# Modulation vector on one NeuronCore: products and row sums on VectorE instead of TensorE

## The chip, the cores and the metric

One Trainium2 chip; the kernel runs on 1 of its NeuronCores. The metric is the device time of one execution in microseconds (us). The engines are TensorE (PE, its weight loads PEld), VectorE (DVE), ScalarE (ACT), GpSimd (POOL) and SyncE (SP), each with its own instruction queue, served in order; they synchronise by semaphores.

## The reference

Two transformer blocks, one after the other, on x of 256 x 1024 in f32. The first has sparse attention (NSA) beside a gated linear recurrence (HGRN2) and a mixture of 32 experts. The second is modulated by a condition vector `c` and has differential attention, a state-space branch and another mixture of 32 experts. What the change concerns is the modulation vector of the second block, a product of one row of 1024 with a matrix of 1024 x 6144 (24 MB of weights):

```python
c_act = jax.nn.silu(c)                      # 1 x 1024
mod = c_act @ w_ada[l] + b_ada[l]           # 1 x 6144
sh1, sc1, g1, sh2, sc2, g2 = jnp.split(mod, 6, axis=-1)
h = _modulate(_rmsnorm(x, norm1_g[l]), sh1, sc1)    # h * (1 + sc1) + sh1
...
x = x + g1[:, None, :] * mix
```

It depends on `c` alone, so it can be computed at any time before the second block. The first block, beside which it is computed, begins with `h = rmsnorm(x)` and `proj = h @ w_in` (1024 x 5400); then come the two mixers, two branch projections, gates, `w_out`, a second norm, the router and the experts.

## The kernel before

All weights come in units of up to 128 partitions x 4096 f32 (2 MB) through a ring of RING = 6 slots. SP issues unit k (`load_unit`, L199) once k - 5 earlier units have been released (`units_used`); a unit is released by a semaphore increment behind its last use, which for the projections and the modulation stands behind ScalarE's copy out of PSUM. Stage one has 27 units: 11 of `w_in`, 12 of `w_ada_2`, then the branch and output projections. The list goes on with the units of the first mixture, of which four are issued by the stage's own SP program.

The order of work in dense stage one is written out by hand as a string of words, ORDER. Every engine walks the same string (`follow`) and runs those words for which it has a function, so the string fixes the order of each engine's queue. The words are:

- F0 to F21: halves of the `w_in` projections, 16 (or 32 shorter) matmuls each. F(2u) and F(2u+1) share a unit. ScalarE copies the result out of PSUM.
- A0 to A11: the modulation, 512 of its 6144 columns each. TensorE multiplies `cwide` (the activated c, each element repeated 32 times) with a unit, 8 row groups x 4 column groups = 64 matmuls (L766); ScalarE copies 128x128 to `modrow` (L624).
- Hpre, H0 to H8, Ho, Hgate, Ht: the recurrence, by levels. In a level VectorE makes operands (L478, L479), then exponents for the next level (L446, L447), which ScalarE exponentiates (L656); TensorE multiplies (L812); VectorE masks and adds the product (L494, L495), which the next H on TensorE waits for.
- Nrope, Nqk, Nkv, Ncmp, Nkc, Nsc, Npc: rotary step on POOL, transposes, and the compressed branch of the attention.
- M0 to M3 and Q0 to Q3: scores and softmax, then transposed probabilities times values. M(n) on VectorE includes the maximum, a wait for ScalarE's exponentials and the scaling.
- Bh0, Bh1, Nout, Bn: the branch projections, the merge and the output projection.

F and A results share two PSUM slots (banks 6 and 7) in turn: the m-th entry of the list FILL (all F and A in their order) waits on TensorE until ScalarE has made m - 2 copies (`s_pev`), and ScalarE makes them in ORDER's order. `junk` is a 128x1024 scratch tile, free until POOL writes `kdup` into it; `lvl` holds the level masks. After stage one come the norm and the router of the first mixture, and then its loop over experts (L1253, L1284), fed by the same ring.

Of the kernel before, what the change touches and what calls it, by code (L numbers as in the profile page):

```python
# [80 lines left out]
def bass_block_pair(nc, A, out):  # L81

    top = ExitStack()
    with top:
# [61 lines left out]
        for w in ORDER.split():  # L146
# [156 lines left out]
        cwide = sbuf(p1, "cwide", [128, KC, 32])  # L303
# [90 lines left out]
        with nc.Block() as block:  # L394
# [39 lines left out]
            def _(v):  # L434
# [317 lines left out]
            def _(pe):  # L752
                nt = nc.tensor
                def Ada(j):

                    m = kept(f"A{j}")
# [1347 lines left out]
```

## Time and profile before

| what | value |
|---|---|
| median of 3 runs | 2094.87 us (2092.41 to 2097.0) |
| the profiled execution's own time | 2097.9 us |
| its span, first to last instruction | 2096.0 us |
| mean granted TensorE clock | 0.895 |
| busy share PE / DVE / ACT / POOL | 81% / 23% / 12% / 5% |
| HBM read over the span | 685.47 MB, 328 GB/s |
| dense stage one, first instruction to X in SBUF | 0 to 354 us |
| norm and router | 354 to 394 us |
| first mixture of experts begins | 393.8 us |

The page is one execution taken by the hardware profiler. Its first part gives each engine's busy time; a busy PE is an average over stages with different limits. Its second part cuts the span into 40 slices and shows, in tenths, how busy the engines and the 16 DMA engines were. The timeline view lists one engine's instructions in order with the idle time before each and what ended it; a run of equal instructions is merged into one row with its count.

### The profile page before, as it was taken

What the parts mean: (1) busy time and instruction counts of PE and PEld (TensorE: products, weight loads), DVE (VectorE), ACT (ScalarE), POOL (GpSimd) and SP (SyncE); (2) the same over time, 40 slices, a digit from 0 to 9 for tenths busy, and PEclk for the clock granted to TensorE, in tenths of its full rate; (3) what the DMA queues carried; (4) which work ended last, traced back from release to release, by engine and by line L of the source; (5) the groups of instructions that cost most, each with busy time, mean ns of one, the idle gap of its engine ahead of it and who ended that gap; (6) DMA issues with size and microseconds to landing.
All of it is one profiled execution on the core that took longest, in us unless ns stands there. A gap on an engine that the chain in (4) does not pass through costs nothing. (4 is left out here: it accounts for less than half of the span.)

```text
span 2096.0 us, 21448 instructions
## 1 busy us (share of the span) xinstructions
PE 1698.7 (81%) x8738; PEld 781.1 (37%) x8738; DVE 488.9 (23%) x733; ACT 247.7 (12%) x426; POOL 110.2 (5%) x262
## 2 busy tenths in 40 slices
PE   6998887656666666497649999999999999999996
PEld 5655653412222222174423333333333333333332
DVE  2622202211110011457551111111111111111113
ACT  2123311100000000113110000000000000000001
POOL 0020000592000000000000000000000000000000
PEclk9999888788888787788778999999999999999998
DMA  9544364599999999722233999999999999999994
GB/s 337 196 159 161 127 260 129 243 421 422 422 422 422 422 422 422 257 93 81 81 140 149 410 428 429 417 424 411 408 427 414 428 430 416 424 410 408 429 419 197
DMA packets 100724, 687.16 MB, mean 328 GB/s; under 512 B 17879, under 2 KB 19080, under 8 KB 51240
## 3 DMA queue, kind: packets, MB, share of 16 engines
q1 hardware_dynamic: 96066, 679.12, 78.9%
q10 hardware_dynamic: 4614, 7.43, 1.1%
q8 instruction: 31, 0.51, 0.1%
q14 instruction: 13, 0.11, 0.0%
HBM read 685.47 MB, written 1.05 MB: 328 GB/s over the span
## 5 line engine op out<-in xcount | busy, mean ns | idle before, releaser
L1257 PE MATMUL ps<-ring,hT 128*64 128x512 f32 x2048 | 465.8, 617 | 0.3 <-DMA ring<-in_w_dram 0.3
L1284 PE MATMUL ps<-ring,m_hidT 128*64 128x512 f32 (+1 forms) x1536 | 308.1, 656 | 56.3 <-DMA ring<-in_w_down_dram 31.4
L1257 PEld LDWEIGHTS ps<-ring,hT 128*64 128x64 f32 x2048 | 150.4, 142 | 316.3 <-issue 316.2
L1253 PE MATMUL ps<-ring,hT 128*32 128x512 f32 x1024 | 161.4, 789 | 109.4 <-DMA ring<-in_w_up_dram 67.2
L1284 PEld LDWEIGHTS ps<-ring,m_hidT 128*64 128x64 f32 (+1 forms) x1536 | 94.5, 138 | 253.5 <-issue 231.0
L1355 DVE TENSOR_SCALAR Wp<-ps 128x1024 f32<-128x1024 f32 x16 | 19.6, 1225 | 484.2 <-PE ps L1257 484.2
L1253 PEld LDWEIGHTS ps<-ring,hT 128*32 128x32 f32 x1024 | 41.7, 140 | 227.4 <-issue 180.5
L791 PE MATMUL ps<-ring,hT 128*128 128x512 f32 (+1 forms) x288 | 121.8, 576 | 0.0
L1211 PEld LDWEIGHTS ps<-m_Pm,hn 128*128 128x128 f32 x832 | 98.4, 198 | 27.7 <-issue 19.9
L1211 PE MATMUL ps<-m_Pm,hn 128*128 128x128 f32 x832 | 103.3, 284 | 6.1 <-DVE m_Pm L1203 6.1
L1367 DVE COPY hT<-ps 128x512 f32<-128x512 f32 x24 | 16.6, 692 | 379.8 <-PE ps L1284 379.8
L1293 PE MATMUL ps<-hT,m_GT 128*128 128x512 f32 x192 | 88.1, 601 | 20.3 <-ACT hT L1315 20.3
L1307 ACT ACTIVATE m_sg<-Wp 128x1024 f32<-128x1024 f32 x16 | 16.9, 1058 | 583.8 <-DVE Wp L1355 583.8
L791 PEld LDWEIGHTS ps<-ring,hT 128*128 128x128 f32 x288 | 53.8, 192 | 56.6 <-issue 54.8
L1351 DVE TENSOR_TENSOR m_hid<-m_sg,ps 128x512 f32<-128x512 f32 x8 | 8.5, 1057 | 246.2 <-PE ps L1253 246.2
L1293 PEld LDWEIGHTS ps<-hT,m_GT 128*128 128x128 f32 x192 | 34.5, 189 | 76.1 <-ACT hT L1315 41.7
L1240 PE MATMUL ps<-b1s,pick 32*128 32x512 f32 x128 | 61.7, 622 | 1.2 <-ACT hT L1217 1.2
L1217 ACT ACTIVATE hT<-ps 128x512 f32<-128x512 f32 x52 | 28.2, 594 | 235.3 <-PE ps L1211 235.3
L1315 ACT ACTIVATE hT<-ps 128x512 f32<-128x512 f32 x24 | 14.3, 597 | 342.6 <-PE ps L1284 342.6
L1370 DVE TENSOR_TENSOR Wp<-Wp,ps 128x1024 f32<-128x1024 f32 x32 | 39.1, 1221 | 41.4 <-PE ps L1293 41.4
L766 PE MATMUL ps<-ring,cwide 128*32 128x128 f32 x768 | 29.7, 319 | 22.8 <-DMA ring<-in_w_ada_dram 17.7
L284 PE MATMUL ps<-CS,hn 128*128 128x128 f32 x64 | 14.0, 393 | 41.2 <-DVE hn L277 32.0
(403 smaller groups left out, 1419.3 us busy)
## 6 DMA issues: line engine op xcount, KB each, us to landing
ring<-in_w_dram SPq DMA_DIRECT2D x192, 2048.0 KB, 14.0
ring<-in_w_gate_dram SPq DMA_DIRECT2D x32, 2048.0 KB, 19.3
ring<-in_w_up_dram SPq DMA_DIRECT2D x32, 2048.0 KB, 20.9
ring<-in_w_down_dram SPq DMA_DIRECT2D x32, 2048.0 KB, 20.4
ring<-in_w_in_dram SPq DMA_DIRECT2D x14, 2048.0 KB, 14.6
ring<-in_w_ada_dram SPq DMA_DIRECT2D x12, 2048.0 KB, 10.1
ring<-in_w_out_dram SPq DMA_DIRECT2D x4, 2048.0 KB, 9.8
ring<-in_w_br_hg_dram SPq DMA_DIRECT2D x1, 2048.0 KB, 7.8
```

The source lines that it names most:

```text
L766: ins = nt.matmul(ps[32 * g:32 * g + 32, 6 + m % 2, 0:128], cwide[:, t, :], w[:, t, 128 * g:128 * g + 128], start=t == 0, stop=t == KC - 1 ...
L791: ins = nt.matmul(ps[:, 6 + m % 2, 0:width], hT[:, t, h * 128:h * 128 + 128], w[:, t, :], start=t == 0, stop=t == KC - 1)
L1211: ins = nc.tensor.matmul(ps[:, A0 + t // 4, (t % 4) * 128:(t % 4) * 128 + 128], hn[:, i, t, :], Pm[:, i, :], start=i == 0, stop=i == NT - 1)
L1217: ins = nc.scalar.activation(xgT[:, 4 * b:4 * b + 4, :].rearrange("p t c -> p (t c)"), ps[:, A0 + b, :], ACT.Copy)
L1240: nt.matmul(ps[:, b, :], pick[:], b1s[:, 512 * b:512 * b + 512], start=True, stop=False, skip_group_check=True)
L1253: ins = nt.matmul(ps[r, u // 2, :], xgT[:, 4 * HALVES[u] + t, r], w[:, c:c + 512], start=u % 2 == 0 and t == 0, stop=u % 2 == 1 and t == 3 ...
L1257: ins = nt.matmul(ps[64 * e:64 * e + 64, b, :], xgT[:, 2 * u + t, 64 * e:64 * e + 64], w[:, c:c + 512], start=False, stop=u == 3 and t == ...
L1284: ins = nt.matmul(ps[r, C0 + h, :], hidT[:, n * u + t, r], w[:, c:c + 512], start=u == 0 and t == 0, stop=n * u + t == FT - 1, tile_positi ...
L1293: ins = nt.matmul(ps[:, (A0, C0)[i] + h, :], GT[:, i, :], y[:, 512 * h:512 * h + 512], start=True, stop=True)
L1307: na.activation(sg[:], gm, ACT.Sigmoid, scale=1.702).then_inc(act1, 1)
L1355: nv.tensor_scalar(gm, ps[:, 0:2, :].rearrange("p b c -> p (b c)"), 7.0, None, ALU.min).then_inc(clip, 1)
L1370: nv.tensor_tensor(acc[:, i, :], acc[:, i, :], ps[:, b:b + 2, :].rearrange("p b c -> p (b c)"), ALU.add).then_inc(sm_, 1)
```

## The change

The 12 modulation units get two words each. A(j) is now VectorE's: `tensor_scalar`, then seven `scalar_tensor_tensor`, over 128x512, multiply each of the unit's 8 row groups by its element of c per partition and add them up in `partial(j)`. B(j) is TensorE's and ScalarE's: 4 matmuls with a matrix of ones add the 128 partitions, and ScalarE copies the result and releases the unit. Partial sums alternate between two buffers: A(j) waits until B(j-2) is done on TensorE. For j < 5 the buffers lie in `junk`, so POOL's rotary work now also waits for B4; later they are a new tile `part` and the first 512 columns of `lvl`. POOL's copy that made `cwide` goes.

ORDER is dealt anew: F0 comes first, A0 to A11 are spread from the start to F20, and no modulation word is left between Bh1 and Bn. The units are loaded in the order of the words A and even F (TURNS). Bh0 on TensorE now waits for the last copy of FILL (that of B11) and no longer for F21's.

```diff
-        ORDER = "A0 A1 F0 F1 Hpre F2 F3 H0 F4 H1 F5 H2 F6 H3 F7 H4 F8 H5 F9 H6 Nrope F10 H7 F11 H8 Nqk F12 Ho Nkv F13 A2 Gate Hgate " \
-                "Ncmp Ht F14 Nkc F15 Nsc A3 F16 Npc M0 F17 SigH Q0 A4 M1 F18 Q1 M2 F19 A5 Q2 A6 M3 F20 F21 Bh0 SigN Q3 Bh1 A7 Nout A8 A9 A10 A11 Bn"
-        FILL = [w for w in ORDER.split() if w[0] in "FA" and w[1].isdigit()]
+        ORDER = "F0 A0 A1 F1 B0 B1 A2 Hpre F2 B2 F3 H0 F4 H1 F5 H2 F6 A3 H3 F7 H4 B3 F8 A4 H5 F9 H6 B4 Nrope F10 A5 H7 F11 H8 B5 Nqk " \
+                "F12 Ho Nkv A6 F13 Gate Hgate B6 Ncmp Ht F14 A7 Nkc F15 Nsc B7 F16 Npc M0 A8 F17 SigH Q0 B8 M1 F18 A9 Q1 M2 F19 B9 " \
+                "Q2 M3 F20 A10 A11 F21 B10 B11 Bh0 SigN Q3 Bh1 Nout Bn"
+        FILL = [w for w in ORDER.split() if w[0] in "FB" and w[1].isdigit()]
+        TURNS = [w.replace("A", "B") for w in ORDER.split() if w == "Bh0" or w[1].isdigit() and (w[0] == "A" or w[0] == "F" and int(w[1:]) % 2 == 0)]
...
-        cwide = sbuf(p1, "cwide", [128, KC, 32])
+        part = sbuf(p1, "part", [128, 512])
...
+        def partial(j):
+
+            if j < 5:
+                return junk[:, 512 * (j % 2):512 * (j % 2) + 512]
+            return part[:] if j % 2 else lvl[:, 0:512]
...
-                g.wait_ge(s_ca, 1)
-                ng.tensor_copy(cwide[:], bc(cv[:].rearrange("p (t c) -> p t c", c=1), [128, KC, 32])).then_inc(s_cw, 1)
                 g.wait_ge(s_cst, 16)
                 g.wait_ge(s_pev, kept("F9"))
+                g.wait_ge(s_proj, kept("B4"))
...
+                def Ada(j):
+                    v.wait_ge(s_ca, 1)
+                    k, out_ = PLACE[f"B{j}"], partial(j)
+                    w = unit(k)
+                    unit_arrived(v, k)
+                    if j >= 2:
+                        v.wait_ge(s_proj, kept(f"B{j - 2}"))
+                    for t in range(KC):
+                        if t == 0:
+                            ins = nv.tensor_scalar(out_, w[:, t, :], cv[:, t:t + 1], None, ALU.mult)
+                        else:
+                            ins = nv.scalar_tensor_tensor(out=out_, in0=w[:, t, :], scalar=cv[:, t:t + 1], in1=out_, op0=ALU.mult, op1=ALU.add)
+                        if t < KC - 1:
+                            link(ins)
+                    ins.then_inc(s_cw, 1)
...
-                    m = kept(f"A{j}")
-                    unit_arrived(pe, PLACE[f"A{j}"])
-                    pe.wait_ge(s_cw, 1)
-                    if m > kept("F21"):
-                        pe.wait_ge(b_hm, 2)
+                    m = kept(f"B{j}")
+                    pe.wait_ge(s_cst, 16)
+                    pe.wait_ge(s_cw, j + 1)
                     if m > 2:
                         pe.wait_ge(s_pev, m - 2)
-                    w = unit(PLACE[f"A{j}"])
-                    for t in range(KC):
-                        for g in range(4):
-                            ins = nt.matmul(ps[32 * g:32 * g + 32, 6 + m % 2, 0:128], cwide[:, t, :], w[:, t, 128 * g:128 * g + 128],
-                                            start=t == 0, stop=t == KC - 1, tile_position=(0, 32 * g), skip_group_check=True)
+                    for g in range(4):
+                        ins = nt.matmul(ps[32 * g:32 * g + 32, 6 + m % 2, 0:128], K("ones")[:, 0:32], partial(j)[:, 128 * g:128 * g + 128],
+                                        start=True, stop=True, tile_position=(0, 32 * g), skip_group_check=True)
                     ins.then_inc(s_proj, 1)
...
-                    pe.wait_ge(s_pev, kept("F21"))
+                    pe.wait_ge(s_pev, len(FILL))
```

## Rows read from the trace of the kernel before

**Rows 1.** Page, 40 slices: busy tenths of the DMA engines

```profile
DMA  9544364599999999722233999999999999999994
```

**Rows 2.** Table of stretches; its last columns: granted clock, DMA share, GB/s

```profile
340.00:394.00 54.00, 32.34 (x130) 23.16 (x132) 18.72 (x51) 9.11 (x17) 7.14 (x29) 0.72 0.38 120
```

**Rows 3.** Page, groups: what, count | busy us, mean ns | idle before

```profile
L766 PE MATMUL ps<-ring,cwide 128*32 128x128 f32 x768 | 29.7, 319 | 22.8 <-DMA ring<-in_w_ada_dram 17.7
```

**Rows 4.** Groups of VectorE by form, columns as in rows 3

```profile
L1362 DVE SCALAR_TENSOR_TENSOR m_hid<-junk,Wp 128x1024 f32<-128x1024 f32 x16 | 30.8, 1927 | 2.2
...
L495 DVE TENSOR_TENSOR W<-W 128x512 f32<-128x512 f32 x14 | 9.8, 697 | 0.5
...
L1682 DVE SCALAR_TENSOR_TENSOR X<-X,st,grow 128x1024 f32<-128x1024 f32 x2 | 2.5, 1282 | 0.0
```

**Rows 5.** Timeline of VectorE: start us, duration us, [idle before]; levels

```profile
67.48 0.69 DVE L494 TENSOR_TENSOR W<-ps,lvl 128x512 f32<-128x512 f32 x1 [4.22 <-PE ps L812]
68.21 0.69 DVE L495 TENSOR_TENSOR W<-W 128x512 f32<-128x512 f32 x1
...
76.14 0.69 DVE L494 TENSOR_TENSOR W<-ps,lvl 128x512 f32<-128x512 f32 x1 [3.13 <-PE ps L812]
```

**Rows 6.** Timeline of TensorE, end of the modulation units

```profile
287.91 1.95 PE L766 MATMUL ps<-ring,cwide 128*32 128x128 f32 x64 [1.51 <-DVE mrg L593]
...
302.77 16.86 PE L961 MATMUL ps<-ring,grow 128*128 128x512 f32 x32 [0.46 <-ACT modrow L624]
```

**Rows 7.** Timeline of TensorE, start of the kernel

```profile
15.88 3.64 PE L766 MATMUL ps<-ring,cwide 128*32 128x128 f32 x64 [15.88 <-DMA ring<-in_w_ada_dram]
21.30 3.64 PE L766 MATMUL ps<-ring,cwide 128*32 128x128 f32 x64 [1.78 <-DMA ring<-in_w_ada_dram]
...
28.13 27.86 PE L797 MATMUL ps<-hT,ring 128*128 128x256 f32 x128 [0.89 <-ACT modrow L624]
56.77 2.02 PE L812 MATMUL ps<-hqT,W 128*128 128x128 f32 x16 [0.78 <-ACT hqT L638]
```

**Rows 8.** Timeline of VectorE, then of ScalarE, start of the kernel

```profile
11.40 3.74 DVE L272 SCALAR_TENSOR_TENSOR hn<-X,st,grow 128x1024 f32<-128x1024 f32 x2
43.01 0.17 DVE L452 TENSOR_TENSOR W<-W 128x4 f32<-128x4 f32 x1 [27.86 <-ACT W L645]
...
51.65 0.58 ACT L638 ACTIVATE hqT<-ps 128x512 f32<-128x512 f32 x1
```

**Rows 9.** Timeline of TensorE, levels

```profile
75.94 7.03 PE L791 MATMUL ps<-ring,hT 128*128 128x512 f32 x16
...
102.58 1.95 PE L812 MATMUL ps<-mrg 128*128 128x128 f32 x16
```

**Rows 10.** Timeline of POOL, then of TensorE, rotary step

```profile
103.33 0.77 POOL L387 TENSOR_TENSOR W<-qkv,CS 128x64 f32<-128x64 f32 x1 [93.69 <-ACT qkv L636]
...
123.28 0.66 PE L845 MATMUL ps<-CS,qkv 128*128 128x128 f32 x4 [2.34 <-POOL hn L431]
```

**Rows 11.** Timeline of VectorE, then of TensorE, compression

```profile
140.28 1.96 DVE L525 TENSOR_TENSOR hn<-W 128x240 f32<-128x240 f32 x4
...
143.71 1.95 PE L766 MATMUL ps<-ring,cwide 128*32 128x128 f32 x64
...
151.30 1.09 PE L836 MATMUL ps<-CS,W 128*128 128x128 f32 x8 [1.76 <-DVE W L516]
```

**Rows 12.** Timeline of TensorE, before Q2

```profile
228.57 1.97 PE L916 MATMUL ps<-CS,hn 128*128 128x128 f32 x16 [2.06 <-DVE hn L588]
```

**Rows 13.** Timeline of TensorE, then of VectorE, from M3 to Bh0

```profile
242.33 2.82 PE L901 MATMUL ps<-X 64*128 64x128 f32 x32
...
259.85 7.11 PE L935 MATMUL ps<-ring,W 128*128 128x512 f32 x16 [0.78 <-ACT mrg L636]
...
254.61 2.29 DVE L588 TENSOR_TENSOR hn<-hn,W 128x2048 f32<-128x2048 f32 x1
```

**Rows 14.** Table of stretches, behind the modulation units

```profile
303.00:308.00 5.00, 5.00 (x6) 1.93 (x7) 0.00 (x0) 0.00 (x0) 0.00 (x0) 0.50 1.03 426
```

More of the change, by code:

```diff
@@ L140, in bass_block_pair @@
                [(C_MRG + 512 * j, C_MRG + 512 * (j + 1)) for j in (2, 3, 0, 1)]
-        ORDER = "A0 A1 F0 F1 Hpre F2 F3 H0 F4 H1 F5 H2 F6 H3 F7 H4 F8 H5 F9 H6 Nrope F10 H7 F11 H8 Nqk F12 Ho Nkv F13 A2 Gate Hgate " \
-                "Ncmp Ht F14 Nkc F15 Nsc A3 F16 Npc M0 F17 SigH Q0 A4 M1 F18 Q1 M2 F19 A5 Q2 A6 M3 F20 F21 Bh0 SigN Q3 Bh1 A7 Nout A8 A9 A10 A11 Bn"
-        FILL = [w for w in ORDER.split() if w[0] in "FA" and w[1].isdigit()]
+        ORDER = "F0 A0 A1 F1 B0 B1 A2 Hpre F2 B2 F3 H0 F4 H1 F5 H2 F6 A3 H3 F7 H4 B3 F8 A4 H5 F9 H6 B4 Nrope F10 A5 H7 F11 H8 B5 Nqk " \
[3 more added lines that the diff above has]
+        TURNS = [w.replace("A", "B") for w in ORDER.split() if w == "Bh0" or w[1].isdigit() and (w[0] == "A" or w[0] == "F" and int(w[1:]) % 2 == 0)]
         PLACE = {}
-        for w in ORDER.split():
+        for w in TURNS:
             if w == "Bh0":
@@ L149, in bass_block_pair @@
                 units += rows(A["w_br_hg"], 0, 4, 4)
-            elif w not in FILL:
-                continue
-            elif w[0] == "A":
+            elif w[0] == "B":
                 PLACE[w] = len(units)
                 units += cols(A["w_ada_2"], 512 * int(w[1:]), 512 * (int(w[1:]) + 1))
-            elif int(w[1:]) % 2 == 0:
+            else:
                 PLACE[w] = PLACE[f"F{int(w[1:]) + 1}"] = len(units)
@@ L158, in bass_block_pair @@
                 units += cols(A["w_in"], c0, c1)
+        given = [PLACE[w] for w in FILL if w[0] == "B" or int(w[1:]) % 2]
+        assert given == sorted(given)
         def kept(w):
@@ L606, in Bn @@
                                          ALU.add).then_inc(b_x, 1)
-                follow(dict(Hpre=Hpre, H=H, Ho=Ho, Hgate=Hgate, Nkv=Nkv, Ncmp=Ncmp, Nsc=Nsc, M=M, Bh=Bh, Bn=Bn))
+                follow(dict(A=Ada, Hpre=Hpre, H=H, Ho=Ho, Hgate=Hgate, Nkv=Nkv, Ncmp=Ncmp, Nsc=Nsc, M=M, Bh=Bh, Bn=Bn))
             @block.scalar
@@ L746, in Bn @@
                                       ACT.Copy).then_inc(b_tk, 1)
-                follow(dict(F=F, A=Ada, Hpre=Hpre, H=H, Ho=Ho, Gate=Gate, SigH=SigH, SigN=SigN, Nqk=Nqk, Nkv=Nkv, Nkc=Nkc, Nsc=Nsc,
+                follow(dict(F=F, B=Ada, Hpre=Hpre, H=H, Ho=Ho, Gate=Gate, SigH=SigH, SigN=SigN, Nqk=Nqk, Nkv=Nkv, Nkc=Nkc, Nsc=Nsc,
                             Npc=Npc, Ht=Ht, M=M, Q=Q, Nout=Nout, Bn=Bn))
@@ L754, in Ada @@
                 def Ada(j):
[L756 to L760 removed]
+                    m = kept(f"B{j}")
+                    pe.wait_ge(s_cst, 16)
+                    pe.wait_ge(s_cw, j + 1)
                     if m > 2:
                         pe.wait_ge(s_pev, m - 2)
[L763 to L767 removed]
+                    for g in range(4):
+                        ins = nt.matmul(ps[32 * g:32 * g + 32, 6 + m % 2, 0:128], K("ones")[:, 0:32], partial(j)[:, 128 * g:128 * g + 128],
+                                        start=True, stop=True, tile_position=(0, 32 * g), skip_group_check=True)
                     ins.then_inc(s_proj, 1)
@@ L985, in Bn @@
                     pe.sem_inc(units_used, 2)
-                follow(dict(F=F, A=Ada, H=H, Ho=Ho, Ht=Ht, Nqk=Nqk, Nkv=Nkv, Ncmp=Ncmp, Nkc=Nkc, Nsc=Nsc, Npc=Npc, M=M, Q=Q,
+                follow(dict(F=F, B=Ada, H=H, Ho=Ho, Ht=Ht, Nqk=Nqk, Nkv=Nkv, Ncmp=Ncmp, Nkc=Nkc, Nsc=Nsc, Npc=Npc, M=M, Q=Q,
                             Bh=Bh, Nout=Nout, Bn=Bn))
```

3 lines of the change are left out of this document (2 added, 1 removed).

## The prediction, made before the changed kernel was run

> **What bounds the kernel now.** I read the page's 40 slices first. They show the DMA engines near saturation in two long stretches, the weight streams of the two mixtures of experts, and lightly used in the dense stages [rows 1]. Then the table of stretches: from 340 to 394 us, where the first router runs, the DMA share is 0.38, because the ring of six weight slots is full and waits [rows 2]. So the first mixture is bound by its weight stream, and that stream starts only when the router behind stage one frees slots. Whatever makes dense stage one shorter or longer moves all that follows by the same amount; only the length of stage one is to be worked out. Third, TensorE's timeline there: it has few gaps, so the stage's length is TensorE's own work plus the places where its queue waits. The modulation matmuls (L766) are 768 instructions with 29.7 us of TensorE's time [rows 3].
>
> **The price of a VectorE unit (ADA).** A unit is one tensor_scalar and seven linked scalar_tensor_tensor over 128x512 f32. No row has exactly this form. The nearest in size is a 128x512 tensor_tensor, L495, at 697 ns; the nearest in form (pointer scalar, two contiguous f32 sources in SBUF) is L1682, 1282 ns for 128x1024, less than twice 697, so 0.65 to 0.75 us for 512 [rows 4]. Linked instructions of 512 follow one another every 0.73 us (67.48 to 68.21) [rows 5]. ADA = 0.69 + 7 x 0.73 = 5.8 us. By contiguous rows it lies between 5.5 and 6.2. The far end is L1362, 1927 ns for 1024 [rows 4]: a step of about 1.04 us and ADA 8.0. L1362 writes a transposed view, the new instructions write contiguously, so I take 5.8. Twelve units are 70 us; VectorE idles more than that in stage one, so the question is only where a unit stands ahead of work that TensorE waits for.
>
> The row L1682 shows full rate for this form. The Trainium skill (Vector Engine (DVE) Microarchitecture Reference, section "7. Points that are easy to get wrong") says that a scalar_tensor_tensor with two non-bf16 SBUF sources runs at half throughput, which speaks against the change; by that rule ADA would be near the far end and the time that of rival 3. The trace does not agree with it.
>
> **What stays on TensorE.** A unit has 4 matmuls instead of 64. 64 took 1.95 us at the higher clock [rows 6] and one lasts 0.32 us in the mean [rows 3], so 4 take about 0.12 + 0.32 = 0.45 us, between 0.3 and 0.8.
>
> **Part by part**, each as the shift of TensorE's next step against the profiled execution; a plus is later.
>
> a) Start to level H0: +2.9. A0 and A1 (3.64 us each, the second after a wait for its weights) leave the front [rows 7]. hn is ready at 15.14 (11.40 + 3.74) [rows 8]. Its 16 transposes, 1.8 to 1.95 us at the higher clock [rows 9], run at the low one from 15.2 to 18.8; hT is kept by 20.0; F0 and F1 take 2 x 6.97 (27.86 / 4) [rows 7] plus 2.2, as F0 begins at the low clock. F1 ends at 36.2; before it ended at 42.1, so 6 us are won. But VectorE's A2 reuses the buffer of A0 and waits for B0, which stands behind F1 on TensorE: A2 runs 36.8 to 42.6, and Hpre is queued behind it. Before, Hpre began at 43.01: nothing of the 6 us is left. From there to the end of ScalarE's Exp it took 8.7 us (43.01 to 51.65) [rows 8], so Exp ends at 51.3. New as well: TensorE writes to two PSUM slots in turn, and with B2 between F2 and F3, F3 needs F2's slot emptied; that copy is queued behind Exp on ScalarE. F3 starts at 51.9 after some 7 us of idle, ends at 58.9, and H0 starts at 59.7 against 56.77 [rows 7]. F2's weights come one unit later; units landed 5.4 us apart (15.88, 21.30), so it lands near 37.6, where F2 is wanted at 37.3, and F3's wait hides the rest.
>
> b) The levels, H0 to H6: +4.5. VectorE is busy 5.5 us in a level (67.48 to 73.01, which is 76.14 less 3.13 of idle) [rows 5]. Now A3 stands before H3 and A4 before H5. From the end of H2 it has 2.9 for its sums (4 x 0.73), three levels and two units: 2.9 + 16.5 + 11.6 = 31.0. TensorE reaches H6 26.64 us after H2 (75.94 to 102.58) [rows 9], with B3 27.1. H6 waits 4.0, and B3 is 0.45.
>
> c) The rotary step: +2.6. POOL began at 103.33, right after F9; TensorE waited 2.34 us for its end and went on at 123.28 [rows 10], 20.7 us after H6's start. POOL now waits for B4 too, queued behind H6: 1.8 + 0.45 + 20.1 = 22.35 after H6's start, +1.65. VectorE is also busier beside POOL (A5). No row shows what that costs; a 128x64 instruction of 0.77 us beside a busy VectorE [rows 10] suggests it isn't free. I add 1, from 0 to 3. Whoever is queued behind POOL's wait is only TensorE's Nqk.
>
> d) Compression: +1.2. A6 stands on VectorE behind the block building that ended at 142.24 (140.28 + 1.96). B6 needs A6, and Ncmp is queued behind B6: 142.24 + 5.8 + 0.6 = 148.6. Ncmp took 3.9 (145.6, the end of A2, to 149.54, which is 151.30 less 1.76), so Ht starts at 152.5 against 151.30 [rows 11].
>
> e) A3 to A6 on TensorE: -5.0. A3 and A4 give 1.5 each, A6 all 1.95, since B6 is counted in d. A5 gives 0: Q2 behind it waited 2.06 us for VectorE already [rows 12], and the wait grows by what A5 gives up. A7, A8 and A9 on VectorE lie in its gaps, A9 ending just before M2's scores come.
>
> f) A10 and A11: +9.8. They stand on VectorE behind M3's softmax, and Bh0 now waits for B11's copy, not for F21's. M3's matmuls ended at 245.15, VectorE at 256.90, and Bh0 began at 259.85, with F20 and F21 in between [rows 13]. Now it is 256.9 + 11.6 + 1.1 (B11, ScalarE's copy, three hand-overs) = 269.6. Q3 and Bh1 are queued behind Bh0.
>
> g) The end: -14.0. From Bh1's end (286.40, 287.91 less 1.51) to Bn's first matmul (302.77) it took 16.4 us [rows 6], for A7 to A11, eight transposes and ScalarE's copies. Left are eight transposes, about 1.1, and two copies of 0.58 [rows 8]: 2.4 with hand-overs.
>
> At one clock: 2.9 + 4.5 + 2.6 + 1.2 - 5.0 + 9.8 - 14.0 = +2.0 us.
>
> **The clock.** Behind the last stall of the old tail TensorE ran at the lower of its two levels, 0.50 from 303 to 308 [rows 14]. Such a stretch costs half its length. The change takes that one away (-2) and puts new waits of 7, 4, 4 and 10 us ahead of F3, H6, Ncmp and Bh0. Behind H6 it is covered, since POOL ends last there (c); for the others I take +2, +1 and +2, from 5 us of low clock each, less where little work follows. Together +3, so +5 in all, with bounds 0 and +11.
>
> **DMA.** The 27 units of stage one are dealt in another order and each is still issued when the slot is freed by ScalarE's copy, which for a vector unit now comes after VectorE and TensorE. All of these lead by some units. The last four before the mixture are issued earlier, which gains nothing: the ring stands full and waiting before 394 anyway [rows 2].
>
> The profiled execution took 2097.9 with a span of 2096.0; +5 makes 2102.9 and 2101.0. The median of the runs is 3 us lower, 2094.87; +5 gives 2099.9, rounded to **2100**.
>
> **Rivals.**
> 1. Faster: the low clock thins out. TensorE's queue is shorter and the stalls of the tail go; if the new waits leave no low clock behind them and old stretches vanish, each gives back half its length. It decides from 2 x 5 = 10 us of low clock less than I count, beyond which the sum turns negative; with 18 us less, 9 us come back and the time is 2091. For it: the old tail's own stretch was 5 us [rows 14]. Against: three of the new waits are longer than any of the old ones in the rows. Chance 0.16.
> 2. Waits dearer: POOL is slowed by 3 us instead of 1, and the low clock lasts twice as long behind the waits for F3, Ncmp and Bh0 (+5). For: the 0.77 us row of POOL. Against: 5 us is the length in the one row that shows it. 2 + 5 on top: 2107. Chance 0.16.
> 3. A dear unit, ADA 8.0, 2.2 more: once at a and d, twice at b and f, 13 us, and some 2 at M2, which A9 would then hold up: 2115. Against: L1682. Chance 0.06.
> That every unit of VectorE were covered (the sum without b, d and f, near -13) is excluded by the orders in the code: F3, H6, Ncmp and Bh0 stand behind them.
>
> **How the numbers follow.** The forecast has 0.62, with 2095 to 2106 as its own range. A measurement of this kernel can tell about 0.2%, 4.2 us, from no change, so 2090.7 to 2099.1 is "same". Of the forecast 0.29 lies there and 0.33 above; of rival 1, 0.13 is faster and 0.03 same. So faster 0.13, same 0.32, slower 0.33 + 0.16 + 0.06 = 0.55. The range 2091 to 2111 leaves out rival 3, half of rival 1 and a little of rival 2.
>
> **What would show it.** F3 idle about 7 us and released by ScalarE; H0 at 60 to 62; H6 waiting some 4 us for VectorE; B6, B10 and B11 each waiting for VectorE, Bh0 about 24.5 us after M3's end; Bn 2.4 us after Bh1; scalar_tensor_tensor at 0.65 to 0.75 us; the first matmul of the mixture 5 us later than before. Wrong would be a unit of 8 us, an F3 that doesn't wait, or the four waits at half their size, which alone would turn the sign.

## The result, and the profile of the changed kernel

The changed kernel takes 2109.73 us in the median of 4 runs (2107.83 to 2113.2), the kernel before 2093.64 us in the same comparison (2091.72 to 2097.0): a ratio of 1.0077, 95% interval 1.0057 to 1.0097. It is slower, by some 16 us. The profiled execution took 2110.98 us with a span of 2109.1, against 2097.9 and 2096.0.

The page of the changed kernel: its first part, then the granted clock and the DMA engines in 40 slices, which answer to [rows 1].

```profile
span 2109.1 us, 20205 instructions
...
PE 1686.1 (80%) x8066; PEld 769.7 (36%) x8066; DVE 555.0 (26%) x829; ACT 247.7 (12%) x426; POOL 111.1 (5%) x261
...
PEclk9999789678887878789677999999999999999998
DMA  9655342599999999732132999999999999999994
```

The slices of the two mixtures look as they did. VectorE rose from 23% to 26% of the span. TensorE's busy time fell from 81% to 80%, although the change takes away 672 of the 768 rows of modulation matmuls: from 1698.7 to 1686.1 us, less than the 29.7 us of [rows 3] that went, so part of what went in work came back as slower work. (The trace counts an f32 matmul twice. The 64 that the description of the kernel before and the prediction count for a unit are 8 x 4 = 32 matmuls of the code, and the 4 that are left appear as x8.)

The price of a VectorE unit, in VectorE's groups by form (columns as in rows 3):

```profile
L460 DVE SCALAR_TENSOR_TENSOR junk<-ring,cv,junk 128x512 f32<-128x512 f32 x35 | 26.3, 752 | 1.2
...
L519 DVE TENSOR_TENSOR W<-W 128x512 f32<-128x512 f32 x14 | 9.8, 697 | 0.5
```

A scalar_tensor_tensor over 128x512 lasts 752 ns, a tensor_tensor of the same size, which answers to L495 in [rows 4], 697. With the tensor_scalar of 0.49 us in front, a unit takes 5.99 us from its first start to its last end (start 36.12, end 42.11).

TensorE's timeline from the start of the kernel, to be read beside [rows 7]:

```profile
14.82 3.46 PE L287 MATMUL ps<-CS,hn 128*128 128x128 f32 x15 [1.25 <-DVE hn L275]
...
18.97 16.62 PE L817 MATMUL ps<-hT,ring 128*128 128x256 f32 x64 [0.38 <-ACT hT L257]
...
37.33 7.17 PE L817 MATMUL ps<-hT,ring 128*128 128x256 f32 x32 [0.53 <-DMA ring<-in_w_in_dram]
...
51.38 8.86 PE L817 MATMUL ps<-hT,ring 128*128 128x256 f32 x32 [6.53 <-ACT hqT L662]
61.02 1.24 PE L832 MATMUL ps<-hqT,W 128*128 128x128 f32 x9 [0.78 <-ACT hqT L662]
```

F2 starts at 37.33, and its second half F3 waits 6.53 us for ScalarE; level H0 starts at 61.02 instead of 56.77. The same timeline from level H6 to the rotary step and to compression (before in [rows 9, 10, 11]):

```profile
112.06 2.99 PE L832 MATMUL ps<-mrg 128*128 128x128 f32 x16 [4.51 <-DVE W L519]
114.98 0.66 PE L786 MATMUL ps<-junk,CS 128*32 128x128 f32 x8
115.56 7.48 PE L811 MATMUL ps<-ring,hT 128*128 128x512 f32 x16
...
138.12 1.12 PE L865 MATMUL ps<-CS,qkv 128*128 128x128 f32 x4 [5.17 <-POOL hn L439]
...
164.08 0.65 PE L786 MATMUL ps<-lvl,CS 128*32 128x128 f32 x8 [4.47 <-issue]
```

H6 waits 4.51 us for VectorE's sum, Nqk 5.17 us for POOL's last instruction (before 2.34), B6 4.47 us; "issue" in that row is a wait that no profiled instruction ends, here VectorE's unit A6. The end of stage one, beside [rows 6, 13]:

```profile
256.86 3.46 PE L921 MATMUL ps<-X 64*128 64x128 f32 x32
...
278.09 0.65 PE L786 MATMUL ps<-lvl,CS 128*32 128x128 f32 x8 [3.84 <-issue]
284.00 0.66 PE L786 MATMUL ps<-part,CS 128*32 128x128 f32 x8 [5.26 <-issue]
285.14 9.71 PE L955 MATMUL ps<-ring,W 128*128 128x512 f32 x16 [0.48 <-ACT modrow L648]
...
312.96 1.06 PE L968 MATMUL ps<-CS,junk 128*128 128x128 f32 x8 [0.30 <-PEq L961]
315.24 13.97 PE L981 MATMUL ps<-ring,grow 128*128 128x512 f32 x32 [1.22 <-issue]
```

From the start of M3's transposed product (256.86) to Bh0 it now takes 28.28 us, before 17.52. From the end of Bh1 to Bn it takes 2.58 us, before 16.37. The output projection starts at 334.91; it started at 325.46. So 9.45 us of the 13.1 us by which the spans differ are lost in stage one.

Stretches of the changed kernel (start:end, length, busy us and instructions of PE, PEld, DVE, ACT, POOL, then granted clock, DMA share, GB/s):

```profile
138.00:142.00 4.00, 3.88 (x17) 3.81 (x18) 0.00 (x0) 0.17 (x1) 0.06 (x1) 0.50 1.05 389
165.00:170.00 5.00, 5.00 (x130) 4.93 (x127) 0.55 (x2) 0.07 (x1) 0.00 (x0) 0.75 1.05 381
...
285.00:290.00 5.00, 4.86 (x6) 2.19 (x7) 0.00 (x0) 3.19 (x2) 0.00 (x0) 0.50 1.02 383
```

The granted clock is given as a share of 2.4 GHz. Behind the waits for Nqk and for B11 TensorE ran at 0.50, the lower of its two levels (1.2 GHz); behind B6 at 0.75 in the mean.

### The profile page after: what moved, and what is told of

It reads as the page before. It is cut to its first block and busy times, and to the rows that moved or that the text cites. A ratio compares the mean times of both kernels' runs of the same rounds, so it can differ in the third digit from the quotient of the medians.

```text
span 2109.1 us, 20205 instructions
## 1 busy us (share of the span) xinstructions
PE 1686.1 (80%) x8066; PEld 769.7 (36%) x8066; DVE 555.0 (26%) x829; ACT 247.7 (12%) x426; POOL 111.1 (5%) x261
## 5 line engine op out<-in xcount | busy, mean ns | idle before, releaser
L1387 DVE COPY hT<-ps 128x512 f32<-128x512 f32 x24 | 16.6, 691 | 384.8 <-PE ps L1304 384.8
L1787 PE MATMUL ps<-hT,ring 128*128 128x256 f32 x192 | 45.0, 397 | 0.7 <-ACT hT L257 0.7
```

The lines of the kernel that those rows point to most:

```text
L1787: ins = nt.matmul(ps[:, 6 + n % 2, cb * 256:cb * 256 + 256], w[:, t, c:c + 128], hT[:, t, :], start=t == 0, stop=t == KC - 1)
```

## The experiments

In the diffs an order is cut to the words that move, and an edit that comes back in a later kernel is only named there; what is neither shown nor named is as in the changed kernel. Every ratio is to the kernel before on the same chip, with its 95% interval; "in the trace" is one profiled execution. The changed kernel itself has 1.0077 and, run again below, 1.0073.

| kernel | median us (before) | ratio | H0 | Nqk | Bh0 | output projection |
|---|---|---|---|---|---|---|
| before | | | 56.77 | 123.28 | 259.85 | 325.46 |
| changed | 2109.73 (2093.64) | 1.0077 [1.0057, 1.0097] | 61.02 | 138.12 | 285.14 | 334.91 |
| after_again | 2111.18 (2097.77) | 1.0073 [1.0044, 1.0102] | 60.69 | 138.01 | 282.81 | 330.32 |
| before_again | 2098.26 (2097.05) | 1.0002 [0.9978, 1.0026] | 56.58 | 123.06 | 258.01 | 323.62 |
| x1_bh_free | 2097.22 (2097.35) | 1.0003 [0.9989, 1.0017] | 60.91 | 138.19 | 273.46 | 321.03 |
| x2_start_free | 2100.45 (2097.35) | 1.0015 [1.0001, 1.0029] | 48.91 | 127.13 | 273.35 | 320.94 |
| x3_pool_unbound | 2101.15 (2097.35) | 1.0023 [1.0009, 1.0037] | 56.59 | 130.05 | 271.56 | 321.56 |
| x8_a5_moved | 2102.47 (2097.77) | 1.0024 [1.0009, 1.0039] | 58.89 | 133.41 | 276.14 | 326.15 |
| x6_levels_free | 2097.80 (2097.05) | 1.0006 [0.9987, 1.0024] | 61.34 | 127.84 | 271.33 | 321.44 |
| x5_one_product | 2077.77 (2097.77) | 0.9907 [0.9885, 0.9929] | 56.16 | 124.03 | 256.88 | 305.78 |
| x7_kept_busy | 2115.60 (2097.77) | 1.0096 [1.0068, 1.0123] | 58.61 | 136.51 | 290.76 | 338.13 |
| x10_busy_short | 2104.10 (2097.05) | 1.0031 [1.0014, 1.0048] | 58.39 | 135.63 | 279.76 | 328.66 |
| x4_fitted | 2078.76 (2097.35) | 0.9918 [0.9897, 0.9939] | 51.73 | 118.76 | 253.83 | 299.57 |
| x9_fitted2 | 2079.57 (2097.05) | 0.9910 [0.9878, 0.9942] | 49.14 | 116.17 | 249.13 | 294.84 |

The theory: the loss is made by VectorE's time at four places, where a unit of 5.9 us stands ahead of work that TensorE waits for, and by the low clock behind these waits. Rivals: the loss is in the new order, the semaphores and the load order as such; or the time of a unit doesn't matter where it stands, since VectorE has little slack at all.

**The changed kernel and the kernel before, once more.**

> The changed kernel itself, unchanged, beside the variants and the kernel before on the same chip. Every theory: about 1.006 to 1.009 times the kernel before. Its second trace tells which of the stretches repeat (the waits ahead of F3, H6, Nqk, Ncmp, Bh0) and which differ from run to run (the 3.6 us that the first trace lost between the output projection of stage one and the second block's first norm): if the latter come back within 1 us, they belong to the change; if they vary by 2 to 4, they don't.

> The kernel before itself, for a second trace of it on another chip or day. Ratio 1.000. If the stretch from the output projection of stage one to the first transposes behind the second block's first norm takes 564 us again (325.46 to 889.86), the 3 to 5 us that most variants lose there belong to the changed kernels; if it takes 567 to 569, they belong to the execution.

The waits repeat: from H0 to H6 51.04 us in both traces of the changed kernel, from H6 to Nqk 26.06 and 26.28, from Nqk to Ht (the transposes behind compression) 31.69 and 31.40; B10 waits 3.84 and 3.26, B11 5.26 and 5.48. The two traces differ by 4.6 us at the output projection, those of before by 1.8. A difference of a few us between single traces is therefore no finding by itself; the waits are. Both runs were also to tell whose the time behind stage one is. From the output projection to the second block's first transposes the changed kernel takes 567.05 and 567.47 us in its two traces; that repeats within 1 us, which by the expectation would make it the change's. The kernel before takes 564.4 and 566.4, and the second value lies between the two that its expectation named. So the two runs don't settle it.

**VectorE's time taken away, everything else left.** Of a unit's eight row groups only the first is multiplied, so the modulation vector lacks 7/8 of its sum (the links between a unit's instructions go with them); order, semaphores, buffers and transfers are the changed kernel's.

```diff
-                    for t in range(KC):
+                    for t in range(1):
```

> Every vector unit makes only the first of its eight row groups (one tensor_scalar instead of eight instructions; the modulation vector is therefore wrong in value), with all words, waits, loads and TensorE's part as in the changed kernel. A unit then takes VectorE 0.5 us instead of 5.9. Places: F3's wait shrinks from 6.5 to about 1 to 2, H6, Ncmp, B10 and B11 don't wait, POOL's step is 20 us: all that the front, TensorE's lighter queue and the tail give remains, 2072 to 2080. If the order, the slots or the semaphores cost it and not VectorE's time, 2100 or more.

The ratio is 0.9907: 1.7% less than the changed kernel, and as much as expected. H0 to H6 takes 46.36 us (51.04), H6 to Nqk 21.51 (26.06). With this the rival that order, semaphores and load order make the loss falls: they are all still there. It shows that VectorE's time makes the loss, not yet at which place.

**The last two units behind Bh0.** A10 and A11 stand behind Bh0, B10 and B11 behind Bh1, and Bh0 waits for F21's copy as in the kernel before. The B words behind F21 wait for the gates too, as the A words did there.

```diff
-... Q2 M3 F20 A10 A11 F21 B10 B11 Bh0 SigN Q3 Bh1 Nout Bn
+... Q2 M3 F20 F21 Bh0 A10 A11 SigN Q3 Bh1 B10 Nout B11 Bn
...
-                    pe.wait_ge(s_pev, len(FILL))
+                    pe.wait_ge(s_pev, kept("F21"))
...
+                    if m > kept("F21"):
+                        pe.wait_ge(b_hm, 2)
```

> Part f undone alone: the order ends M3 F20 F21 Bh0 A10 A11 SigN Q3 Bh1 B10 Nout B11 Bn, and Bh0 waits for F21's copy again. All else as in the changed kernel. Theory of places (the loss stands where TensorE's next word is queued behind a vector unit): Bh0 starts 0.8 us behind F21 as before (shift against the changed kernel about -11 us, and -2.6 for the low clock behind that wait), the two short B words and their wait for the gate behind Bh1 cost about 2 to 3, so 2099 to 2102 (-8 to -11). Theory of volume (twelve units of VectorE cost what they cost, wherever they stand): 2110, no change. Theory that the loss is made behind stage one (router, block change, instruction loading): no change beyond 2 us.

TensorE's timeline of this kernel from F20 on:

```profile
258.09 14.60 PE L811 MATMUL ps<-ring,hT 128*128 128x512 f32 x32
273.46 7.10 PE L955 MATMUL ps<-ring,W 128*128 128x512 f32 x16 [0.78 <-ACT mrg L658]
...
299.90 0.43 PE L786 MATMUL ps<-lvl,CS 128*32 128x128 f32 x8 [1.51 <-DVE mrg L615]
```

Bh0 waits 0.78 us and lasts 7.10 instead of 9.71; B10 waits 1.51 where it now stands. The ratio falls to 1.0003. Two units moved out of the way give 0.7%, some 14 us, a few more than expected. By the traces M0 to Bh0 takes 77.3 us instead of 88.75, of which 9.1 are the waits for B10 and B11, and Bh0 itself is 2.6 shorter at the higher clock.

**The start.** A2 behind Hpre and F2, B2 behind H0. Since units are loaded in the order of the words, this also brings F2's weights one unit earlier.

```diff
-F0 A0 A1 F1 B0 B1 A2 Hpre F2 B2 F3 H0 F4 ...
+F0 A0 A1 F1 B0 B1 Hpre F2 A2 F3 H0 B2 F4 ...
```

> Part a undone in its order alone: A2 stands behind Hpre and F2 on VectorE, B2 behind H0 on TensorE (F0 A0 A1 F1 B0 B1 Hpre F2 A2 F3 H0 B2 F4), the rest as changed. Places: Hpre starts about 6 us earlier, F3 needs B1's copy and not F2's, so its 6.5 us wait goes; H0 starts near 51 instead of 61.0 and all that follows is 8 to 10 us earlier: 2100 to 2102. Volume or a loss behind stage one: 2110.

TensorE's timeline of this kernel, its start:

```profile
18.84 14.08 PE L815 MATMUL ps<-hT,ring 128*128 128x256 f32 x64 [0.47 <-ACT hT L255]
...
34.05 14.08 PE L815 MATMUL ps<-hT,ring 128*128 128x256 f32 x64
48.91 2.02 PE L830 MATMUL ps<-hqT,W 128*128 128x128 f32 x16 [0.78 <-ACT hqT L660]
```

F2 and F3 run as one row of 14.08 us, the wait of 6.53 is gone, and H0 starts at 48.91: earlier than in the kernel before, since two modulation units no longer stand there. The ratio is 1.0015, 0.6% under the changed kernel. F0 and F1 took 14.08 us here and 16.62 there, with the same words ahead of them, so some 2.5 us of the 12.1 at H0 are not the edit's. The load order has a share too: in the five traces in which A2 stands ahead of F2 and F0 and F1 took 14.08, F2 waited 3.1 to 3.4 us for its weights. The gain belongs to the two moves together.

**POOL's wait for B4, and what VectorE does beside POOL.** Two kernels. In the first the partial sums of A3 and A4 get places that POOL doesn't write, so POOL waits for B2 only. In the second POOL still waits for B4, but A5 moves from beside POOL's step to behind H8.

```diff
-            if j < 5:
+            if j < 3:
...
-            return part[:] if j % 2 else lvl[:, 0:512]
+            return (W1[:, 4096:4608] if j == 4 else part[:] if j % 2 else lvl[:, 0:512])
...
-                g.wait_ge(s_proj, kept("B4"))
+                g.wait_ge(s_proj, kept("B2"))
```

> Only POOL's new wait is taken away: the partial sums of A3 and A4 lie in other tiles (part and a free piece of W1), so POOL waits for B2, long done, and for F9's copy as before. VectorE's words stay where they are. Places: POOL starts its rotary step near 108 instead of 115.8, and TensorE's Nqk is no longer held by it: its 5.2 us of idle go, total -4 to -5, about 2105. If it is VectorE beside POOL that makes the step long (22.2 us instead of 19.9), the step stays at 22 us but ends before H8, and the gain is the same; if the wait were not the cause, Nqk would still wait.

```diff
-... H6 B4 Nrope F10 A5 H7 F11 H8 B5 Nqk F12 Ho Nkv ...
+... H6 B4 Nrope F10 H7 F11 H8 A5 Nqk F12 B5 Ho Nkv ...
```

> Only A5 is moved, from between H6 and H7 to behind H8 on VectorE, with B5 behind F12 on TensorE, so that VectorE does not work on it beside POOL's rotary step; POOL waits for B4 as in the changed kernel. Contention theory (POOL is slowed by VectorE beside it): the step takes about 20 us instead of 22.2 and Nqk starts 2 to 3 us earlier, 2107. If the step's length has another cause, it stays at 22 us and the time at 2110.

The stretch in which POOL runs, its 43 instructions from first to last, in the changed kernel (columns as above):

```profile
115.84:138.06 22.22, 17.11 (x64) 8.93 (x64) 12.47 (x18) 1.61 (x4) 19.04 (x43) 0.96 0.52 184
```

The same for the first of the two:

```profile
106.22:130.00 23.78, 21.96 (x88) 13.04 (x88) 17.20 (x25) 2.81 (x5) 20.61 (x43) 0.86 0.52 178
```

And for the second, with A5 moved:

```profile
114.47:133.35 18.88, 16.51 (x56) 8.66 (x56) 8.69 (x11) 1.33 (x3) 15.71 (x43) 1.00 0.41 137
```

POOL's 43 instructions took 22.22 us with VectorE busy for 12.47 of them, 23.78 with 17.20, and 18.88 with 8.69. In the kernel before it was 19.89 with 8.85, in x6_levels_free 19.89 with 10.32, in x5_one_product 18.94 with 7.60. So POOL is slower by and large the more VectorE does beside it; the busy time alone doesn't fix it, since 8.69 and 8.85 give 18.88 and 19.89. In the first kernel POOL starts 1.4 us before H6 instead of 3.8 us behind it and needs 23.78 us. Nqk's wait for it falls from 5.17 to 0.47 us, as expected, and H6 to Nqk from 26.06 to 22.43. It doesn't come down to the 20.70 of the kernel before, because H6 and F10 behind the wait for VectorE last 3.75 and 7.80 us against 1.95 and 7.03. The second shows the slowing by itself: the wait stays, POOL's step falls by 3.3 us. Both end 0.5% under the changed kernel, 4 to 5 us lower than expected. In place the gains are 3.6 and 2.6 us, about as expected; the traces also reached H0 4.4 and 2.1 us earlier than the changed kernel's, with an identical start. How much of the medians that is isn't known.

How it comes about can be read in the changed kernel. POOL's timeline:

```profile
121.06 0.71 POOL L398 TENSOR_TENSOR W<-qkv,CS 128x16 f32<-128x16 f32 x1
121.85 0.71 POOL L399 TENSOR_TENSOR W<-qkv,CS 128x16 f32<-128x16 f32 x1
122.64 0.71 POOL L400 TENSOR_TENSOR qkv<-W 128x16 f32<-128x16 f32 x1
...
129.92 0.22 POOL L396 TENSOR_TENSOR W<-qkv,CS 128x16 f32<-128x16 f32 x1
```

VectorE's timeline at the same time, where A5 runs:

```profile
118.58 5.47 DVE L460 SCALAR_TENSOR_TENSOR part<-ring,cv,part 128x512 f32<-128x512 f32 x7
```

The same 128x16 instruction lasts 0.22 us once VectorE is free (129.92), and 0.71 beside A5's scalar_tensor_tensors; there POOL's instructions start 0.79 us apart (121.06, 121.85, 122.64), and seven linked instructions of VectorE in 5.47 us, 0.75 us each, are 0.79 us apart too. One POOL instruction goes for each of VectorE's. The Trainium skill (SBUF — State Buffer, section "SBUF: two separate sides") says that VectorE and GpSimd share one pair of ports under an exclusive lock, and that a VectorE instruction with two SBUF inputs holds it for its whole length against a GpSimd instruction that reads SBUF. The trace agrees: 0.71 us for what takes 0.22 alone.

**The levels.** A3 and A4 behind H8, A5 behind Nkv, A6 and A7 behind Ncmp. Only A0 to A2 keep their sums in `junk` (`if j < 3`), and POOL waits for B2.

```diff
-... F6 A3 H3 F7 H4 B3 F8 A4 H5 F9 H6 B4 Nrope F10 A5 H7 F11 H8 B5 Nqk F12 Ho Nkv A6 F13 Gate Hgate B6 Ncmp Ht F14 A7 Nkc F15 Nsc B7 ...
+... F6 H3 F7 H4 F8 H5 F9 H6 Nrope F10 H7 F11 H8 A3 A4 Nqk F12 B3 Ho Nkv A5 B4 F13 Gate Hgate B5 Ncmp Ht F14 A6 A7 Nkc F15 B6 Nsc B7 ...
```

> Parts b and c undone together: no vector unit stands in the levels H0 to H8. A3 and A4 are behind H8, A5 behind Nkv, A6 and A7 behind Ncmp, and POOL waits for B2 only. Start, Ncmp's wait and Bh0's wait stay as changed. Places: H6 doesn't wait (-4.5) and has no B words ahead (-0.9), POOL starts at F9's copy and takes 20 us, Nqk waits some 2.3 as in the kernel before: Nqk 10 us earlier than in the changed kernel, time 2098 to 2101, ratio 1.002 to 1.004. Volume: 1.0075.

TensorE's timeline of this kernel, at H6 and at Nqk:

```profile
107.15 1.95 PE L830 MATMUL ps<-mrg 128*128 128x128 f32 x16
...
127.84 0.66 PE L863 MATMUL ps<-CS,qkv 128*128 128x128 f32 x4 [2.33 <-POOL hn L437]
```

H0 to H6 takes 45.81 us and H6 to Nqk 20.69, with a wait of 2.33 for POOL: the kernel before has 45.81, 20.70 and 2.34. In the prediction's terms steps b and c are gone to the hundredth, and the ratio is 1.0006, somewhat better than expected. Nothing else in this stretch is dearer.

**The waits filled with work.** Matmuls of constants into the PSUM slot that B6, B10 and B11 are about to write stand ahead of their waits for VectorE. They are meant to add work and take away nothing but TensorE's idle time.

```diff
-                    pe.wait_ge(s_cw, j + 1)
                     if m > 2:
                         pe.wait_ge(s_pev, m - 2)
+                    for _ in range({6: 9, 10: 7, 11: 11}.get(j, 0)):
+                        nt.matmul(ps[:, 6 + m % 2, :], K("ones"), CS[:, 0:512], start=True, stop=True, skip_group_check=True)
+                    pe.wait_ge(s_cw, j + 1)
```

> The changed kernel with matmuls of constants into the same PSUM slot, that nobody reads, ahead of the wait for the vector unit in B6 (9 of 128x512), B10 (7) and B11 (11), 0.44 us each, so that they fill the waits of 4.5, 3.8 and 5.3 us and end before VectorE does. Clock theory (the waits cost more than their length, because TensorE comes out of them at the lower level): Ncmp takes 3.9 instead of 5.1, Bh0 7.1 instead of 9.7, Q3 follows earlier; the time falls by 3 to 5 us though work was added, 2105. If the low clock is not the waits' doing: no change, or 1 us more.

TensorE's timeline of this kernel ahead of Bh0:

```profile
280.21 9.71 PE L783 MATMUL ps<-CS 128*128 128x512 f32 x22
...
290.76 7.10 PE L955 MATMUL ps<-ring,W 128*128 128x512 f32 x16 [0.49 <-ACT modrow L646]
```

The stretch around Bh0:

```profile
285.00:298.00 13.00, 12.51 (x39) 5.45 (x38) 0.10 (x1) 3.47 (x3) 0.00 (x0) 1.00 0.58 227
```

This run was mis-sized. A filling matmul took 0.88 us, twice what I had counted, so 11 of them lasted 9.71 us and outlasted the wait of 5.26. The kernel didn't become faster, 1.0096, and whether it is slower than the changed kernel's 1.0077 the intervals don't tell. But Bh0 behind them lasted 7.10 us at a clock of 1.00, where the changed kernel has 9.71 at 0.50. The second try has 4, 3 and 5 of them.

> The filling matmuls of constants again, now 4, 3 and 5 of them: the run with 9, 7 and 11 showed that each takes 0.88 us and not 0.44, so that they outlasted the waits by 3.4, 2.4 and 4.4 us. Now 3.5, 2.6 and 4.4 us of filling lie inside waits of 4.5, 3.8 and 5.3. Clock theory: Ncmp 3.9 to 4.5 us, Bh0 7.1 instead of 8.9 to 9.7, total -2 to -4 against the changed kernel, ratio 1.0055 to 1.0065. If the low clock behind the waits costs nothing that counts: 1.0075.

TensorE's timeline of this kernel at B6:

```profile
156.84 3.60 PE L783 MATMUL ps<-CS 128*128 128x512 f32 x8
161.43 0.43 PE L786 MATMUL ps<-lvl,CS 128*32 128x128 f32 x8 [0.99 <-DVE lvl L458]
```

The stretch around it:

```profile
160.00:170.00 10.00, 9.01 (x154) 6.43 (x153) 6.42 (x17) 3.08 (x5) 0.00 (x0) 1.00 1.02 383
```

The filling takes 3.60 us, B6 waits 0.99 more, and compression behind it runs at 1.00. Nqk to Ht takes 30.03 us instead of 31.69. Bh0 lasts 7.10 us. The ratio is 1.0031, 0.4% under the changed kernel, although the kernel does 12 useless matmuls more and waits for VectorE just as long. So the low clock behind a wait is the wait's doing: with the wait filled it isn't there. What it costs the kernel is less clear. The median gained more than expected, but part of what Bh0 wins is lost again behind it: from Bh0's start to the output projection it takes 48.90 us, against 49.77 and 47.51 in the two traces of the changed kernel, and from H0 to the output projection 270.27 against 273.89 and 269.63. The start of its trace (H0 at 58.39) was also 2.6 us luckier than the changed kernel's. How much of the 0.4% is the clock's isn't shown.

**All units in VectorE's idle places.** From A3 on no unit stands within the levels H0 to H8 or beside POOL's step, and Ncmp waits for none on TensorE; A10 and A11 stand between M2 and M3, beside TensorE's Q2. As in x6_levels_free, `junk` serves A0 to A2 only and POOL waits for B2. The order whole:

```diff
+F0 A0 A1 F1 B0 B1 Hpre F2 A2 F3 H0 B2 F4 H1 F5 H2 F6 H3 F7 H4 F8 H5 F9 H6 Nrope F10 H7 F11 H8 A3 A4 Nqk
+F12 B3 Ho Nkv B4 F13 Gate Hgate Ncmp Ht F14 A5 A6 Nkc F15 B5 Nsc B6 A7 F16 Npc M0 B7 A8 F17 SigH Q0 B8
+M1 F18 A9 Q1 M2 F19 B9 A10 A11 Q2 B10 M3 B11 F20 F21 Bh0 SigN Q3 Bh1 Nout Bn
```

> All twelve units with the same arithmetic, each put where the trace shows VectorE idle for at least 6 us: A0, A1 at the start, A2 behind Hpre, A3 and A4 behind H8, A5 and A6 behind Ncmp, A7 behind Nsc, A8 behind M0, A9 behind M1, A10 and A11 behind M2; each B one word or more behind its A. POOL waits as before. Places: H0 near 51 (-6 against the kernel before), no wait at H6, Nqk, Ncmp or Bh0, A2 to A6 on TensorE give 6 (12.6 less ten short words of 0.45 and the part that Q2's wait takes), the tail 14 and its low clock 2 to 3: about -28 against the kernel before, 2065 (2060 to 2075). Volume: near 2110. If something behind stage one costs 4 to 6 us for any such kernel: 2070.

TensorE's timeline of this kernel, the waits that are left near its end, and Bh0:

```profile
221.87 3.36 PE L934 MATMUL ps<-CS,hn 128*128 128x128 f32 x16 [3.61 <-DVE hn L610]
...
245.94 7.11 PE L809 MATMUL ps<-ring,hT 128*128 128x512 f32 x16 [1.88 <-ACT modrow L646]
253.83 7.10 PE L953 MATMUL ps<-ring,W 128*128 128x512 f32 x16 [0.78 <-ACT mrg L658]
```

The ratio is 0.9918. That is level with x5_one_product, 0.9907, in which VectorE does an eighth of the work in the old order. With the units in better places all 70 us of them reach the same time. It doesn't show that they cost nothing there: no run has this order with short units, and in the traces this order reaches the output projection 6.2 us earlier than x5_one_product. Q2 waits 3.61 us for the softmax (before 2.06, [rows 12]), F21 1.88 for B11's copy. By its trace the output projection starts 25.9 us earlier than before, by its median the kernel gains 18.6. Expected were 2060 to 2075 us; the median lies 3.8 us above that.

The last one moves B11 ahead of M3, to take F21's wait away.

```diff
-... Q2 B10 M3 B11 F20 F21 Bh0 ...
+... Q2 B10 B11 M3 F20 F21 Bh0 ...
```

> The version with all units in idle places once more, with B11 ahead of M3 instead of behind it: there F21's slot waited 1.9 us for B11's copy, which was queued behind M3's exponentials on ScalarE. Expected 1 to 2 us less than that version: ratio 0.991 or a little below.

F21's wait is gone (F20 and F21 are one row of 14.00 us), and B11 waits 1.06 us for VectorE instead. 0.9910, the same as x4_fitted within the intervals; the 1 to 2 us that were expected are too small to be seen. Both beat the kernel before by 0.8 to 0.9% and the changed kernel by 1.6%.

## Why the prediction was right, and where not

The sign is right and the time, 2109.7, lies in the range of 2091 to 2111, but outside the forecast's own range of 2095 to 2106: forecast were 5 us more than before, measured are 16. The steps below account for 4.45 of the missing 11 us; the rest is time that the prediction's sum doesn't have at all. That the result still lies in the range, 1.3 us under its upper end, is in part luck. Rival 2, waits dearer by POOL and by the clock, is the nearest at 2107, and half of it came true. POOL's step was slowed by 2.33 us, but the low clock did not last twice as long behind F3, Ncmp and Bh0: F3 lasts 8.86 us against 7, Bh0 9.71 against 7.1, and the whole of Ncmp's step has 2.67 where 1.2 + 1 were forecast. It stood where neither the forecast nor the rival had it, at H6 and at Nqk. The steps, each with its share of the clock as the prediction gave it:

| step | forecast us | measured us |
|---|---|---|
| a, start to H0 | 2.9 + 2 | 4.25 |
| b, H0 to H6 | 4.5 | 5.23 |
| c, H6 to Nqk | 2.6 | 5.36 |
| d, Nqk to Ht | 1.2 + 1 | 3.67 |
| e, Ht to M3's product | -5.0 | -3.98 |
| f, to Bh0, and on to the end of Bh1 | 9.8 + 2 | 10.76 + 0.97 |
| g, end of Bh1 to Bn | -14.0 | -13.79 |
| Bn to the output projection | -2 | -3.02 |
| sum at the output projection | +5.0 | +9.45 |

**The price of a unit** was forecast at 5.8 us from L1682, L495 and the linked steps of the levels; it is 5.99 with hand-overs, 5.47 of it the seven scalar_tensor_tensors. Rival 3, a unit of 8 us, is out. The rule that the prediction weighed (the Trainium skill, Vector Engine (DVE) Microarchitecture Reference, section "7. Points that are easy to get wrong": half throughput for this form) is now tested by the instruction itself: 752 ns against 697 for a tensor_tensor of the same size. It doesn't hold here. B's four matmuls take 0.43 us, forecast 0.45.

**Steps b, e, f and g** came out near their forecasts, each wait on its instruction: H6 4.51 us (4.0 forecast), B10 and B11 9.10, Bn 2.58 us behind Bh1 (2.4). f needs care: I put 2 us of clock into it, and Bh0 at 9.71 instead of 7.1 shows 2.6; Q3's product behind it gives 1.5 back, 5.29 against 6.83, so 0.97 is left. x1_bh_free takes f away and x6_levels_free b, and both then have the numbers that they should have.

**Step a** was right in its end and in its means: F3 waits 6.53 us (about 7 forecast) for ScalarE. That its size came out within 0.65 us is luck. With the same start H0 lies at 58.39 to 58.89 in three other traces and at 56.59 in a fourth, a step a of 2 us or of nothing. The difference begins in F0 and F1, 16.62 or 14.08 us. The granted clock reads 1.00 from 13 to 33 us in the slow trace and in x2_start_free's quick one alike, so that column doesn't explain it.

**Step c failed**, as the largest miss: 2.6 forecast, 5.36 measured. Against this trace of before it splits exactly. POOL started 0.75 us behind H6's start before (102.58 to 103.33) and 3.78 us behind it now (112.06 to 115.84), +3.03; its step went from 19.89 to 22.22 us, +2.33. Two sentences were wrong. The first is "I add 1, from 0 to 3" for the contention: the size was 2.3, within the bounds, and x8_a5_moved, in which the step takes 18.88 us without A5 beside it, shows that it is A5 that makes it. The second is a reason, "Behind H6 it is covered, since POOL ends last there". H6 runs behind a wait of 4.51 us and lasts 2.99 us instead of 1.95, B4 0.66 instead of 0.43, and POOL waits for B4 by the very edit whose price I had just worked out. The granted clock from 112 to 115.5 us is 0.63, so the low clock stood ahead of POOL and not beside it. These 1.3 us (1.04 + 0.23) were forecast at nothing.

**Step d** was mis-sized, 3.67 against 2.2. Ncmp's own part, from F13's start to Ht, has 2.67 (17.23 against 14.56), near its forecast; with the filling of x10_busy_short the step takes 1.66 us less. The other 1.0 is the low clock behind Nqk's wait of 5.17 us, for which I had put nothing: its four rows last 1.12, 1.06, 1.06 and 1.06 us. Here the first trace of before flatters the change, for there the clock fell behind the wait of 2.34 us too:

```profile
124.98 1.06 PE L848 MATMUL ps<-CS,junk 128*128 128x128 f32 x4
125.84 7.95 PE L791 MATMUL ps<-ring,hT 128*128 128x512 f32 x16
```

In before_again these rows last 0.60 and 7.03 us, and Nqk to Ht takes 26.34 instead of 28.02. Against that trace step d is 5.35.

**Behind stage one** the prediction said that all that follows moves by the same amount. That held only in part. The first matmul of the mixture, forecast 5 us later, starts 11.2 us later (404.98 against 393.76), 1.8 us more than the output projection. From the output projection's start to the end of the span it took 1770.5 and 1773.6 us in the two traces of before, and 1774.2 and 1777.2 in the two of the changed kernel. In the ten experiments it lies anywhere from 1771.0 to 1778.3, in no order that follows what they do in stage one. The first part of it, up to the second block's first norm, is 564.4 and 566.4 in before and 564.1 to 570.2 in the others. It may be the spread of executions, as x8_a5_moved and x6_levels_free with 564.7 and 564.1 suggest; but in eleven of the twelve comparisons of kernels with VectorE units (all but x5_one_product) the median is further above before's, or less far below it, than the output projection is shifted against before's first trace, by about 6 us in the mean (4, against before's second trace). Of the changed kernel's 16 us about 9.5 are placed in stage one by its first trace, 3.7 lie behind it, and the rest is between median and trace. Its cause is open; none of the runs tells it apart.

**The pieces don't add.** Against the changed kernel x1 gives 0.7%, x2 0.6%, x6 0.7%, and the three together would be 2.0%; x4_fitted, which frees all three places in its own way and Ncmp's too, gives 1.6%. That the low clock behind one wait and the next wait cover one another would do this, and so would lucky starts and the time behind stage one; neither is shown.

## What to carry to other kernels

When work moves to an idle engine, its total against that engine's idle time says nothing: the same 70 us of VectorE cost +0.75% in one order and let the kernel gain 0.8% in another. Price each unit at its place, by what is queued behind it and who waits for that; and where the moved unit makes a wait for TensorE, look for a slower clock in the work behind it, up to the next join, and ask whether the other engine at that join starts before or behind the slowed work. Keep VectorE's long two-input work away from a chain of small POOL instructions: A5 beside it made 22.22 us of what took 18.88 without.

## What the runs showed of the hardware

- POOL's 43 small instructions took 18.88 to 23.78 us, depending on what VectorE did beside them; a 128x16 tensor_tensor takes 0.22 us alone and 0.71 beside scalar_tensor_tensors of 128x512.
- The same first two projections ran 14.08 us in seven traces and 16.2 to 16.6 in five, with the same instructions ahead of them in the same order. H0 of kernels with an identical start lay between 56.6 and 61.3 us. Both traces of the kernel before, where modulation matmuls came first, agree within 0.2 us. So a single trace of the changed kernel is uncertain by 4 to 5 us from its part up to H0 alone. The granted clock doesn't tell the two kinds apart: it reads 1.00 there in both.
- TensorE comes out of a wait filled with useless work at the higher clock: Bh0 lasted 7.10 us at 1.00 instead of 9.71 at 0.50. 12 filling matmuls of 0.88 us went with a median 0.4% lower, 27 of them, which outlasted the waits, with none.
- The low clock differs between executions of the same kernel: behind a wait of 2.3 us F12 took 7.95 us in one trace of the kernel before and 7.03 in the other.
